# Gated delta rule groups: three unrolled copies become a loop, and two weight splits move into the solve's steps

## The diff under test

Groups 1 to 3 run as a hardware loop on GpSimd, ScalarE, VectorE and TensorE, in the form that the attention groups have already; panel numbers and counts of semaphores then come from the loop's register. On GpSimd, two subtractions of weight panels (`low(10)` and `low(11)`), which stood behind the 27 steps, stand inside them, after the masks of steps 5 and 9, in all four groups. ScalarE's rounding of the same panels stood, and stands, after its copies of steps 5 and 9.

```diff
         def gdn_panel(j, g):
 
-            return P_GDN + (16 * g - 4 if g else 0) + j, None, 0
-
-        def gdn_groups(group):
-
-            for g in range(NG):
-                group(g, g == 0)
+            return (P_GDN + j, None, 0) if isinstance(g, int) and g == 0 else (P_GDN - 4 + j, g, 16)
...
                     pool.tensor_tensor(CL[s % 2][0:n, :, 0:n], M[c][0:n, :, 0:n],
                                        mats[0:n, LEVEL + l, 0:n].unsqueeze(1).to_broadcast([n, HG, n]),
                                        ALU.mult).then_inc(sem("g_cl"), 1)
-                for j in range(10, 12 if first else 16):
-                    low(j)
-            gdn_groups(gdn_group)
+                    if s in (5, 9):
+                        low(10 + (s - 5) // 4)
+                if not first:
+                    for j in range(12, 16):
+                        low(j)
+            mla_loop(pool, gdn_group)
...
-            gdn_groups(gdn_group)
+            mla_loop(act, gdn_group)
...
-            gdn_groups(gdn_group)
+            mla_loop(dve, gdn_group)
...
-            gdn_groups(gdn_group)
+            mla_loop(pe, gdn_group)
```

## The computation

```python
def gated_delta_rule_chunked(q, k, v, beta, g):      # 16 value heads
    ...
    gc = jnp.cumsum(g, axis=-1)
    decay = jnp.exp(jnp.where(incl, gc[..., :, None] - gc[..., None, :], -jnp.inf))
    kb = k * beta[..., None]
    vb = v * beta[..., None]
    m = jnp.einsum('bhnid,bhnjd->bhnij', kb, k) * jnp.where(strict, decay, 0.0)
    rhs = jnp.concatenate([vb, kb * jnp.exp(gc)[..., None]], axis=-1)
    sol = lax.linalg.triangular_solve(m + eye, rhs, left_side=True, lower=True, unit_diagonal=True)
    u, w = sol[..., :dv], sol[..., dv:]
    ...
    def step(state, xs):
        u_c, w_c, qd_c, kd_c, a_c, gl_c = xs
        v_new = u_c - jnp.einsum('bhcd,bhde->bhce', w_c, state)
        o_c = jnp.einsum('bhcd,bhde->bhce', qd_c, state) + jnp.einsum('bhij,bhje->bhie', a_c, v_new)
        state = state * gl_c[..., None, None] + jnp.einsum('bhcd,bhce->bhde', kd_c, v_new)
        return state, o_c

def gdn_mixer(h, w_in, conv_w, a_log, dt_bias, out_norm, w_out):
    proj = h @ w_in
    ...
    o = gated_delta_rule_chunked(q, k, v, beta, g)
    o = rmsnorm_2(o, out_norm) * jax.nn.silu(z.astype(jnp.float32).reshape(B, L, GDN_V_HEADS, GDN_DV))
    return o.reshape(B, L, GDN_V_W).astype(h.dtype) @ w_out
```

## Where the time went without the edit

| | |
|---|---|
| time, median of 3 runs | 2211.52 us (2209.64 to 2216.65) |
| profiled execution, its own time | 2209.64 us |
| its span in the profile | 2207.6 us |
| TensorE matmuls busy | 2047.7 us (93%) |
| TensorE weight loads busy | 1713.5 us (78%) |
| VectorE busy | 999.9 us (45%) |
| ScalarE busy | 859.7 us (39%) |
| GpSimd busy | 761.1 us (34%) |

### Its profile

How to read it: one execution, slowest core, us unless ns; L and a number is a source line. 1 busy time by engine, 2 the same in 40 slices (tenths; PEclk the granted TensorE clock), 3 DMA queues, 4 the chain that set the end, 5 groups by cost and what they waited for, 6 DMA issues and landing times.

```text
span 2207.6 us, 32062 instructions
## 1 busy us (share of the span) xinstructions
PE 2047.7 (93%) x12221; PEld 1713.5 (78%) x12293; DVE 999.9 (45%) x1693; ACT 859.7 (39%) x1540; POOL 761.1 (34%) x402
## 2 busy tenths in 40 slices
PE   6999998899999979989999999999956899999994
PEld 4677777577878769989999999999845667777763
DVE  6422132613123256457446645663535455454554
ACT  4556532423232246236334523642323343333432
POOL 3232243444343426504622651364222212231222
PEclk9999999899999989999999999999978999999997
DMA  5122122132232312002111200111111112111210
GB/s 176 47 67 67 58 94 87 48 105 85 79 112 86 96 53 83 11 11 67 30 39 39 77 21 29 58 48 30 42 66 48 57 32 65 43 63 48 67 48 38
DMA packets 37954, 133.50 MB, mean 60 GB/s; under 512 B 5328, under 2 KB 5584, under 8 KB 37456
## 3 DMA queue, kind: packets, MB, share of 16 engines
q1 hardware_dynamic: 37552, 127.57, 18.7%
q10 hardware_dynamic: 288, 4.33, 0.5%
HBM read 127.62 MB, written 4.26 MB: 60 GB/s over the span
## 4 chain that ended last, share of the span: by engine, by line
PE 52%; DVE 8%; ACT 3%; issue 1%; DMA 0%; POOL 0%; POOLq 0%; DVEq 0%; ACTq 0%
PE ps L259 9%; PE ps L261 8%; PE ps L260 8%; PE ps L1986 4%; PE ps L2017 4%; PE ps L2296 3%; PE ps L2265 2%; PE ps L2264 2%; PE ps L2000 2%; DVE aux_f L1281 2%; PE ps L1874 1%; PE ps L2286 1%; PE ps L2134 1%; PE ps L2039 1%; PE ps L2129 1%
## 5 line engine op out<-in xcount | busy, mean ns | idle before, releaser
L254 POOL TENSOR_TENSOR wsp<-raw,wsp 128x1024 fp32r<-128x1024 f32 x231 | 555.1, 2408 | 1229.1 <-ACT wsp L249 1229.0
L259 PE MATMUL ps<-h_split,wsp 128*128 128x264 f32 (+1 forms) x1536 | 535.7, 349 | 32.5 <-DVE h_split L387 28.6
L260 PE MATMUL ps<-h_split,wsp 128*128 128x264 f32 (+1 forms) x1536 | 522.9, 340 | 0.0
L261 PE MATMUL ps<-h_split,wsp 128*128 128x264 f32 (+1 forms) x1536 | 522.5, 340 | 0.0
L259 PEld LDWEIGHTS ps<-h_split,wsp 128*128 128x128 f32 x1536 | 295.2, 192 | 73.6 <-issue 31.4
L261 PEld LDWEIGHTS ps<-h_split,wsp 128*128 128x128 f32 x1536 | 294.2, 192 | 32.7
L260 PEld LDWEIGHTS ps<-h_split,wsp 128*128 128x128 f32 x1536 | 295.1, 192 | 31.5
L249 ACT ACTIVATE wsp<-raw 128x1024 fp32r<-128x1024 f32 x231 | 241.1, 1050 | 115.2 <-PE ps L261 113.6
L259 PE MATMUL ps<-y_split,wsp 128*128 128x512 f32 x448 | 179.0, 400 | 7.1 <-ACT work L749 3.3
L260 PE MATMUL ps<-y_split,wsp 128*128 128x512 f32 x448 | 176.9, 395 | 0.0
L261 PE MATMUL ps<-y_split,wsp 128*128 128x512 f32 x448 | 176.5, 394 | 0.0
(11 more groups left out here) (328 smaller groups left out, 3493.7 us busy)
## 6 DMA issues: line engine op xcount, KB each, us to landing
raw<-in_w SPq DMA_DIRECT2D x231, 512.0 KB, 3.5
x_home<-x_res ACTq DMA_DIRECT2D x1, 2112.0 KB, 6.7
x_res<-x_home ACTq DMA_DIRECT2D x1, 2112.0 KB, 8.5
x_res<-in_x SPq DMA_DIRECT2D x4, 512.0 KB, 5.3
out<-x_res SPq DMA_DIRECT2D x8, 256.0 KB, 2.0
mats<-in_mats SPq DMA_DIRECT2D x1, 1088.0 KB, 8.1
rope<-in_rope SPq DMA_DIRECT2D x1, 528.0 KB, 5.2
small<-in_w_pool SPq DMA_DIRECT2D x1, 256.0 KB, 11.4
```

The costliest lines, as they stand in the source:

```text
L254: pool.tensor_tensor(wsp[:, s, 1, :], raw[:, s, :], wsp[:, s, 0, :].bitcast(F32), ALU.subtract).then_inc(lo_ready, 1)
L259: pe.matmul(o, wh, xh, start=start, stop=False)
L260: pe.matmul(o, wh, xl, start=False, stop=False)
L261: return pe.matmul(o, wl, xh, start=False, stop=stop)
```

## Forecast, written ahead of the run

The prediction took TensorE to bound the kernel where the change acts. It added 32 us of stalls over four groups and 6 us for the loop to 2211.5 us, giving 2249 us, range 2232 to 2263.

## Timing with the edit

The edit cost 2.5% of the run time.

The changed kernel takes 2264.68 us (median of 4 runs, 2263.72 to 2268.48) against 2210.58 us for the kernel before (median of 4): a ratio of 1.0246, 95% interval 1.0219 to 1.0272. That is 54 us slower; the forecast was 2249 us with a range of 2232 to 2263.

A forecast was written before the change was run, and what follows sets the result against it.

The forecast's parts named there:

- GpSimd, in order, would hold the next mask back until ScalarE's half had come and been subtracted: GpSimd's masks for steps 6 and 10: each comes late, stalling TensorE 4.5 and 3.4 us a group.
- The sum: Whole kernel: 2211.5 us before, plus 32 for stalls over four groups and 6 for the loop, makes 2249 us.
- a wait of 4 us costs 4 us: Steps 6 and 10: stalls of 4.5 and 3.4 us counted as 7.9 us lost a group, 32 us over four.
- The sum's term for the waits: TensorE's stalls at steps 6 and 10: 7.9 us a group, 32 us over four groups.
- TensorE is the engine without gaps there: Triangular solves of a group: TensorE busy 60.7 of 61.4 us, so holding up one product moves the end.
- the subtractions taken from the end of the steps would give nothing back: Behind the steps: GpSimd loses 4.66 us of work nobody on the path waited for, so little comes back.
- the loop costs about 6 us: Looped groups: a few gaps like the attention loop's 0.41 us, 1 to 3 us per group; least certain term.
- The strongest way to no loss: Later in the group: TensorE's idle time absorbs the stalls, loop free, time stays 2212 us; within 0.3% given 0.06.

## Looking back

### Why the prediction was too low

The main cause of the loss is the new place of two subtractions on GpSimd: there GpSimd waits for ScalarE with a mask behind it that TensorE needs, and TensorE loses time twice, by standing idle and by a lower clock behind each wait. With that move alone, and the groups unrolled, the kernel took 2258.36 us against 2217.16 on that chip (1.0198), and the 27 steps of a group grew from 53.1 to about 65.6 us. With the loop alone it took 2221.68 us (1.0029).

**That GpSimd, in order, would hold the next mask back until ScalarE's half had come and been subtracted: right, in mechanism and size.** The sum put the waits at 4.5 and 3.4 us a group; TensorE waited 4.39 and 3.37 us, 31.0 us over the four groups, against 32 in the sum. It is the order and not the subtraction's own time: with the same subtractions two steps later GpSimd waited 0.28 us for ScalarE instead of 4.33, the steps took 54.2 to 54.5 us, and the kernel 2224.76 us (1.0046).

**That a wait of 4 us costs 4 us: wrong, and the step that failed.** The sum's term for the waits was TensorE's idle time alone, 7.9 us a group and 32 in all, with nothing for the time behind a wait; a group's steps grew by 12.1 to 12.9 us, 50 in all. In group 2 the products behind the two waits ran at a granted clock of 0.58 (for 3.47 us) and 0.52 (for 6.85 us), so eight instructions that had lasted 1.06 us lasted 2.08. Of the 50 us by which the steps grew, 31.0 are idle time; the other 19 are TensorE's own products taking longer, at a mean clock of 0.92 over the steps instead of 1.00. The run that shows it gave TensorE 7.2 us of products that nobody reads to do in each group's two waits: the clock stayed at 1.00, the steps fell by about 4 us a group (16 of the 19), and the kernel took 2251.81 us (1.0171 of the kernel before, against 1.0246 without them), although it did more. With the 19 us the sum of 2249 us would have been 2268, against 2264.68 measured. The Trainium skill, in "TensorE: Matmul & The Clock Gate", section "Part 1: The HAM clock gate", says that the array's clock is gated to half unless recent activity releases it. The trace agrees: 0.50 behind each of the eight waits, 1.00 again after some us of products.

**That TensorE is the engine without gaps there, and that a wait in the steps therefore moves the end: right.** TensorE had been busy for 60.70 of 61.40 us. That stretch reaches some us past the last step, but from the first mask to the end of the last it is the same, 54.31 of 54.35 us.

**That the subtractions taken from the end of the steps would give nothing back: right for the stretch behind the steps.** From the last mask to the group's last product took 72.9, 74.3 and 74.5 us in groups 1 to 3 before, and 73.5, 76.3 and 73.6 us after, no shorter in sum.

**That the loop costs about 6 us: right in size by luck, wrong in place.** The prediction took it from a gap of 0.41 us in the attention loop and thought of such gaps along the path. With the loop alone the kernel lost about 6 us (1.0029), but inside the steps only 0.3 us a group. Between the groups the time grew by 3.9, 3.8 and 0.5 us, and the 3.9 stand ahead of the first looped group, where no branch back is taken: there TensorE waited 3.00 us instead of 0.66 for a copy on VectorE that happened to be held up (last section). What the loop itself has is an edge: TensorE stood 3.88 and 3.84 us at the two edges with nothing to wait for in the profile, and then ran 5 us at a granted clock of 0.50 and 0.57; part of that took the place of a wait that had been there. The Trainium skill, in "Runtime: NRT & Kernel Launch", section "Instruction fetch mechanics", says that a taken branch to code that is not at hand makes the engine wait for a fetch. The trace agrees as far as it goes: in each of the two gaps one packet of 16 KB moved on a queue for instructions, and TensorE started 1.65 and 1.63 us after it had ended; no run varied it, and whose instructions they were is not shown. At the attention loop's edge, where 2.56 us of products stand right in front of it, the chain of waits showed no such gap.

The strongest way to no loss, that idle time later in the group would absorb the waits, did not come about: the chunk stage kept its length.

### What to carry to other kernels

On an engine that works in order, look at what stands behind an instruction that waits: here a 2.34 us job that nobody needed yet held up a 1.27 us job that TensorE needed at once, because the former's input came from another engine 4.3 us later. Price a wait on TensorE as idle time plus what a lower clock behind it may cost; here that made 12.5 us of 7.8. It is not sure for every wait: behind the waits of 0.7 us, two steps later, the clock stayed at 1.00, and a wait of 3.00 us at the start of a group was followed by 1.00 in the changed kernel and by 0.66 (over 2.95 us) in the one with the loop alone. When a job has to go into such a chain, put it where its input is already there: two steps later it cost about 1 us a group instead of 12.

### What was not expected of the hardware

At the start of groups 1 to 3 VectorE copies two small tables while GpSimd begins a subtraction. In the kernel before, the second copy took 0.17 us at one of these starts and 2.35 us at the two others (timeline, before):

```profile
995.60 2.53 POOL L254 TENSOR_TENSOR wsp<-raw,wsp 128x1024 fp32r<-128x1024 f32 x1 [58.19 <-ACT wsp L249]
...
995.73 0.17 DVE L1266 COPY cwg<-conv_w 128x32 f32<-128x32 f32 x1
...
1191.39 2.46 POOL L254 TENSOR_TENSOR wsp<-raw,wsp 128x1024 fp32r<-128x1024 f32 x1 [8.27 <-ACT wsp L249]
...
1191.53 2.35 DVE L1266 COPY cwg<-conv_w 128x32 f32<-128x32 f32 x1
1193.94 3.68 PE L1874 MATMUL ps<-mats,smg 128*128 128x128 f32 x16 [2.84 <-DVE cwg L1266]
```

The slow copy ends with GpSimd's instruction. TensorE waits 2.84 us for that copy, and its next sixteen instructions take 3.68 us instead of the 2.05 that they take at the start with the fast copy. The starts do not tell the two cases apart: in both the subtraction begins 0.13 or 0.14 us ahead of the second copy. In the unrolled kernel with the subtractions moved it was the first start that had the slow copy and the other two the fast one, and its stretches between groups are 4 us shorter in sum. With the loop the first start had the slow copy, which is most of the 3.9 us ahead of the first looped group; at the loop's two edges VectorE came 2 us later (its own gap there), when the subtraction was over or nearly so, and its second copy took 0.17 us, so the loop's edge took the place of a wait that had been there. The Trainium skill, in "SBUF — State Buffer", section "SBUF: two separate sides", says that GpSimd and VectorE, the latter in instructions of certain modes or with two inputs in SBUF, share one pair of ports, and that whoever starts first keeps the other out for the whole instruction; the slow copies agree, with 2.35 us against 0.17. In the fast case the copy ran at once although the subtraction is recorded as begun, so the recorded starts do not show who came first. What decides it stays open: no run set the order on purpose, and which group's start had the slow copy is luck here.
